# Regrouping layer 0's sixteen experts: from twelve tiles to eleven

## The edit

Layer 0's table has eleven tiles in place of twelve: places 0, 1, 2, 5, 6 and 7 alone at 128 rows, 3 with 15 and 4 with 14 at 96 and 32 rows, 8 to 10 with 13 to 11 at 64 rows each. `room` (rows of a place beyond 64), the tile number and the first row follow the new table, the bound on overflow tiles goes from 9 to 11, and the waits for the stores of result tiles count them by buffer, since layer 0 now has an odd number of tiles.

```diff
--- before.py
+++ after.py
@@ -40,11 +40,11 @@
 R_Q, R_K, R_V, R_G = 1408, 1792, 2176, 2560
 
 
-OV_MAX = [9, 6]
-
-ONE_EACH, PAIRED = [(2 + i, P) for i in range(6)], [((8 + i, 64), (15 - i, 64)) for i in range(4)]
+OV_MAX = [11, 6]
+
 TILE = [
-    [[(0, P)], [(1, P)]] + [[x] for x in ONE_EACH] + [list(x) for x in PAIRED],
+    [[(r, P)] for r in (0, 1, 2, 5, 6, 7)] + [[(3 + i, 96), (15 - i, 32)] for i in range(2)] +
+    [[(8 + i, 64), (13 - i, 64)] for i in range(3)],
     [[(0, 64), (1, 64)]] + [[(2 + i, 96), (15 - i, 32)] for i in range(3)] + [[(5 + i, 64), (12 - i, 64)] for i in range(4)],
 ]
 TILES = [len(x) for x in TILE]
@@ -468,6 +468,10 @@
         moe_gate = [Z[:, NT * IN_COLS - D * (2 - s):NT * IN_COLS - D * (1 - s)] for s in range(2)]
         rtmp = Z[:, 8192:NT * IN_COLS]
         rows = [Z[:, 1024 * i:1024 * (i + 1)] for i in range(5)]
+
+        def stores_before(l, parity):
+
+            return 16 * ((TILES_BEFORE[l] + 1 - parity) // 2)
 
         def overflow(eng, l, tile, ready):
 
@@ -1344,7 +1348,7 @@
                     act.wait_ge(ada_mm, job + 1)
                     A(ada_partial(job), ps[:, ada_bank(job), :], ACT.Copy).then_inc(ada_kept, 1)
                 moe(l)
-                overflow(act, l, ov_tile(l), lambda: act.wait_ge(y_out[1], 16 * TILES_BEFORE[l + 1] // 2))
+                overflow(act, l, ov_tile(l), lambda: [act.wait_ge(y_out[i], stores_before(l + 1, i)) for i in range(2)])
             for t in range(LT):
                 combine(1, (t,))
             for t in range(LT):
@@ -1751,7 +1755,12 @@
 
                     c = pl.shape[1]
                     if l == 0:
-                        return scalar(new(c), pl, 8.0, ALU.is_lt, 64.0, ALU.mult), None
+                        more = scalar(new(c), pl, 8.0, ALU.is_lt, 64.0, ALU.mult)
+                        t = new(c)
+                        for edge in (3.0, 14.0):
+                            fused(more, scalar(t, pl, edge, ALU.is_ge), -32.0, more, ALU.mult, ALU.add)
+                        fused(more, scalar(t, pl, 5.0, ALU.is_ge), 32.0, more, ALU.mult, ALU.add)
+                        return more, None
                     last = scalar(new(c), pl, 13.0, ALU.is_ge, 32.0, ALU.mult)
                     wide = scalar(new(c), pl, 5.0, ALU.is_lt, 32.0, ALU.mult)
                     first = scalar(new(c), pl, 2.0, ALU.is_lt, 32.0, ALU.mult)
@@ -1779,9 +1788,13 @@
                 lane, tile, row0 = new(uses), new(uses), new(uses)
                 more, last = room(pl)
                 if l == 0:
-                    scalar(tile, pl, -1.0, ALU.mult, 23.0, ALU.add)
+                    scalar(tile, pl, -1.0, ALU.mult, 21.0, ALU.add)
                     link(tt(tile, tile, pl, ALU.min))
-                    scalar(row0, pl, 12.0, ALU.is_ge, 64.0, ALU.mult)
+                    at_least = new(uses)
+                    for edge, add in ((3.0, 3.0), (5.0, -5.0), (8.0, 2.0)):
+                        fused(tile, scalar(at_least, pl, edge, ALU.is_ge), add, tile, ALU.mult, ALU.add)
+                    scalar(row0, pl, 11.0, ALU.is_ge, 64.0, ALU.mult)
+                    fused(row0, scalar(at_least, pl, 14.0, ALU.is_ge), 32.0, row0, ALU.mult, ALU.add)
                 else:
                     scalar(tile, pl, -1.0, ALU.mult, 16.0, ALU.add)
                     fused(tile, pl, -1.0, tile, ALU.add, ALU.min)
@@ -2178,7 +2191,7 @@
                 for e in range(TILES[l] - late, TILES[l]):
                     y_store(e)
                 for i in range(2):
-                    pool.wait_ge(y_out[i], 16 * TILES_BEFORE[l + 1] // 2)
+                    pool.wait_ge(y_out[i], stores_before(l + 1, i))
 
                 pool.wait_ge(y_zero, 16 * sum(OV_MAX[:l + 1]))
 
```

## The computation

```python
def _moe(h, w_router, b_router, w1, w3, w2):          # D_MODEL 1024, D_EXPERT 512, float32
    logits = jnp.einsum('btd,de->bte', h, w_router).astype(jnp.float32) + b_router.astype(jnp.float32)
    probs = jax.nn.softmax(logits, axis=-1)
...
    w, idx = lax.top_k(cand, TOP_K)                   # 2 of the 4 experts of the best group
    w = w / w.sum(-1, keepdims=True)
    gates = (jax.nn.one_hot(idx, N_EXPERTS, dtype=jnp.float32) * w[..., None]).sum(-2).astype(h.dtype)
    out = jnp.zeros_like(h)
    for e in range(N_EXPERTS):
        act = jax.nn.silu(h @ w1[e]) * (h @ w3[e])
        out = out + gates[..., e:e + 1] * (act @ w2[e])
    return out
```

## The kernel as it stood

| | before |
|---|---|
| median of 3 runs | 1366.4 us (1363.89 to 1371.6) |
| profiled execution | 1364.36 us, span 1362.6 us |
| TensorE matmul busy | 1077.2 us, 79% of the span |
| VectorE / ScalarE busy | 498.6 us / 363.9 us |
| chain that ended last | PE 54%, DMA 23%, DVE 12%, ACT 5% |
| transfers of expert weights | 96 of 2 MB |
| gathers into tiles | 20 (12 in layer 0, 8 in layer 1) |
| moved in all | 341.90 MB, mean 251 GB/s |

### One profiled run, no edit

One profiled execution on the slowest core, in us unless ns is written; L12 is line 12 of the kernel. 1 busy time (PEld: TensorE's weight loads), 2 busy tenths in 40 slices (PEclk: granted clock), 3 DMA queues, 4 the chain that ended last, 5 costly groups with the idle time before them and its releaser, 6 DMA issues.

```text
span 1362.6 us, 13705 instructions
## 1 busy us (share of the span) xinstructions
PE 1077.2 (79%) x5288; PEld 620.2 (46%) x5288; DVE 498.6 (37%) x1014; ACT 363.9 (27%) x707; POOL 119.0 (9%) x190
## 2 busy tenths in 40 slices
PE   2599999976999699999877279998577687778760
PEld 0178785632455355555332168876334232233220
DVE  2453466654555243333000563475544401000002
ACT  2242227553021033323100452245511001000001
POOL 1100003001101300000000200030000100000001
PEclk9799999988997799999998569998787699899995
DMA  9951328038416999999998832354034499999963
GB/s 326 383 168 62 123 67 290 17 120 309 174 70 258 378 351 357 342 359 354 428 427 334 289 134 71 124 171 155 5 124 165 162 420 428 426 428 428 427 260 123
DMA packets 73607, 341.90 MB, mean 251 GB/s; under 512 B 6420, under 2 KB 8499, under 8 KB 61244
## 3 DMA queue, kind: packets, MB, share of 16 engines
q1 hardware_dynamic: 55712, 284.18, 53.8%
q0 software_dynamic: 16960, 53.88, 11.1%
q10 hardware_dynamic: 864, 2.87, 0.6%
HBM read 326.07 MB, written 24.67 MB: 257 GB/s over the span
## 4 chain that ended last, share of the span: by engine, by line
PE 54%; DMA 23%; DVE 12%; ACT 5%; issue 3%; SPq 2%; POOL 1%; POOLq 0%; DVEq 0%; ACTq 0%
DMA sb_ring<-in_w_exp 17%; PE ps L856 16%; PE ps L789 6%; PE ps L631 5%; PE ps L632 5%; PE ps L633 5%; DVE sb_r L1367 3%; PE ps L576 2%; DVE sb_z L1367 2%; PE ps L697 2%; SPq L493 2%; PE ps L669 1%; DMA sb_ring<-in_w_ada 1%; PE ps L897 1%; PE ps L684 1%
## 5 line engine op out<-in xcount | busy, mean ns | idle before, releaser
L856 PE MATMUL ps<-sb_ring,sb_z 128*64 128x512 f32 (+2 forms) x1216 | 293.0, 614 | 37.6 <-DMA sb_ring<-in_w_exp 33.6
L856 PEld LDWEIGHTS ps<-sb_ring,sb_z 128*64 128x64 f32 (+2 forms) x1216 | 112.2, 143 | 200.9 <-issue 200.4
L631 PE MATMUL ps<-sb_win_hi,sb_h_hi 128*128 128x512 f32 (+3 forms) x368 | 142.9, 388 | 24.2 <-DVE sb_win_lo L1367 22.2
L632 PE MATMUL ps<-sb_win_lo,sb_h_hi 128*128 128x512 f32 (+3 forms) x368 | 141.2, 384 | 0.0
L633 PE MATMUL ps<-sb_win_hi,sb_h_lo 128*128 128x512 f32 (+3 forms) x368 | 140.8, 382 | 0.0
L897 PE MATMUL ps<-sb_ring,sb_r 128*64 128x512 f32 (+1 forms) x480 | 97.0, 675 | 33.6 <-DMA sb_ring<-in_w_exp 33.6
L1367 DVE TENSOR_TENSOR sb_win_lo<-sb_ring,sb_win_hi 128x512 fp32r<-128x512 f32 (+1 forms) x112 | 73.0, 671 | 119.6 <-ACT sb_win_hi L1086 119.6
L1086 ACT ACTIVATE sb_win_hi<-sb_ring 128x512 fp32r<-128x512 f32 (+1 forms) x112 | 66.9, 616 | 143.8 <-PE ps L633 143.7
L1860 DVE COPY sb_z<-ps 128x512 f32<-128x512 f32 x20 | 13.8, 692 | 229.9 <-PE ps L897 219.0
L631 PEld LDWEIGHTS ps<-sb_win_hi,sb_h_hi 128*128 128x128 f32 x368 | 72.6, 197 | 40.9 <-issue 19.4
L789 PE MATMUL ps<-sb_ring,sb_transposed 128*128 128x512 f32 x192 | 88.0, 616 | 3.9 <-ACT sb_transposed L1050 2.7
(11 more groups left out here) (209 smaller groups left out, 1315.1 us busy)
## 6 DMA issues: line engine op xcount, KB each, us to landing
sb_ring<-in_w_exp SPq DMA_DIRECT2D x96, 2048.0 KB, 18.0
sb_ring<-in_w_ada SPq DMA_DIRECT2D x24, 2048.0 KB, 12.4
sb_ring<-in_w_in SPq DMA_DIRECT2D x10, 2048.0 KB, 19.8
y_scratch<-sb_z POOLq DMA_DIRECT2D x20, 512.0 KB, 10.7
sb_ring<-in_w_out SPq DMA_DIRECT2D x4, 2048.0 KB, 10.1
y_scratch<-in_zeros POOLq DMA_DIRECT2D x15, 512.0 KB, 14.9
sb_z<-mod_scratch POOLq DMA_DIRECT2D x10, 512.0 KB, 5.9
sb_ring<-in_w_in SPq DMA_DIRECT2D x2, 1536.0 KB, 6.9
```

The lines of the kernel that those rows point to most:

```text
L631: mm(o, x_hi, w_hi[:, lo:hi], start=(k == 0), stop=False)
L632: mm(o, x_hi, w_lo[:, lo:hi], start=False, stop=False)
L856: last = mm(ps[at, m, :], xgT[n % 2][:, k, at], ring[:, blocks[half] % RING, k * F:(k + 1) * F], start=(k == 0), stop=(k == KD - 1))
```

## Measured

Change in run time: -0.74%.

| | before | after |
|---|---|---|
| median of 6 runs each | 1367.11 us | 1358.10 us (1352.97 to 1360.44) |
| ratio, 95% interval | | 0.9926 (0.9898 to 0.9953) |
| ratio when timed again, 95% interval | | 0.9932 (0.9903 to 0.9961) |
| profiled execution, span | 1364.36 us, 1362.6 us | 1359.97 us, 1358.2 us |
| gathers into tiles, weight transfers | 20, 96 | 19, 96 |

A forecast was written before the change was run, and what follows sets the result against it. Layer 0's expert stage was taken as bound by TensorE in single tiles and by expert weights in pairs. The exchange's -10.97 us plus 3.7 us of routing gave -7.3 us: 1359.0 us predicted, range 1352.5 to 1365.5.

The forecast's parts named there:

- Two single tiles less: Layer 0's expert stage: two steady TensorE-bound single tiles, 21.15 us each, leave the path, saving 42.30 us.
- One pair more: Layer 0's expert stage: one more steady pair, waiting for expert weights at 429 GB/s, adds 31.33 us.
- A pair of 96 and 32 rows costs what one of 64 and 64 costs: Layer 0's pairs: the row division should not matter, since the same weights move; no cost was forecast.
- three pieces: Layer 0's pairs: three pieces of 96 and 32 rows move the same weights as two of 64.
- The added routing arithmetic: Ahead of layer 0's expert stage: 20 small dependent VectorE operations cost about 4 us, 3.7 us of it on the path.
- the slack: Between the comparisons' end at 443.95 us and TensorE's slot-token matmuls at 444.27: only about 0.3 us.
- this delay: Start of layer 0's expert stage: moved 3.7 us later by the added operations, counted fully in the sum.
- The rival: Layer 0's expert stage: an overflow tile adds some 37 us, giving about 1396 us; chance of slower 0.11.

## Afterwards

### Why the prediction was right in its sum and off in some of its terms

The main cause of the gain is the exchange of two single-expert tiles, bound by TensorE, for one more pair, bound by the weight stream: inside the stage it saves 42.1 us and costs 29.9 us. The arithmetic added to the routing takes 4.7 us of that back. By the means of two profiles of each kernel the stage changed by -42.06 + 29.94 + 4.69 = -7.43 us; the timed ratio is 0.9926 (0.9898 to 0.9953), and 0.9932 (0.9903 to 0.9961) when timed again.

- **Two single tiles less, forecast 42.30 us: 42.1 us measured.** From the first tile's transposes to the first pair eight single tiles took 168.3 and 169.1 us before, six took 127.1 and 126.2 us after. Behind the first of them these tiles follow each other every 21.15 to 21.18 us in both kernels, with TensorE busy 17.82 of 18 us where that was read. With the weight stream at 345 GB/s there they leave part of the 429 GB/s unused that it reaches in pairs.
- **One pair more, forecast 31.33 us: 29.9 us measured.** That is from two profiles of each kernel. Over all profiles four pairs take 121.3 to 124.4 us to the last store (mean of three 122.6), five take 152.1 to 154.0 us (mean of four 152.9), a difference of 30.3 us, and six take 184.0 us (one profile). The forecast used a single period from one place in one profile, and the parts vary by up to 3.1 us between executions.
- **A pair of 96 and 32 rows costs what one of 64 and 64 costs, as was said.** With all five pairs at 64 and 64 rows and the same routing arithmetic (rows beyond 64 of two places are left out) the kernel had a ratio of 0.9922 to before, and the pairs took 152.10 us, against 152.26 and 153.35 us. The forecast spoke of three pieces where there are four, which changes nothing: the 64 matmuls of the one's first product take 7.08 us where the 32 of the other take 7.09, and in the pairs the chain waits for weights anyway.
- **The added routing arithmetic, forecast 3.7 us on the path: 4.7 us measured, with two errors against each other.** The operations cost 4.13 us, as forecast (about 4). But the slack was taken as 0.3 us, from the end of both comparisons that give each token its row, while TensorE needs only the first of the two to start the list for the gathers: in the changed kernel it starts 0.75 us after the first one began, with the second still running. In the old kernel the comparisons began at 442.66 and the list at 444.27, so the slack was 444.27 - (442.66 + 0.75) = 0.86 us. And the list's matmuls themselves, which the forecast held to be unchanged, grew from 1.91 to 3.14 us, and to 3.62 us in a second profile of the changed kernel, since TensorE now sits idle for 3.3 us ahead of them and the granted clock falls in that wait or while they run (0.59 and 0.50 over them, 1.00 before). Together that is 4.13 - 0.86 + 1.23 = 4.5 us, and 5.0 us in the second profile; the first tile in fact started 4.6 and 4.8 us later.
- **That this delay is paid, and not caught up, was right.** The twelve old tiles with nothing but the 20 operations added were 3.7 us slower (ratio 1.0027, 1.0004 to 1.0049). Eleven tiles of 64 and 64 rows without the operations, with rows beyond 64 of two places left out, were 13.9 us faster than before (0.9898, 0.9866 to 0.9929), with the operations 10.7 us (0.9922, 0.9893 to 0.9950). Six to eight TensorE-bound tiles stand behind the late start and keep their period. In single profiles the last store came 2.2 to 6.3 us later with the operations than without; the pairs' part alone differs by 3.1 us between two executions of one kernel.
- **That the stage's -7.4 us lies so near the forecast -7.3 us is in part luck.** The pair was 1.4 us cheaper than forecast and the routing 1.0 us dearer, which nearly cancel, and the two profiles of before differ by 3.9 us in the stage.
- **The rival didn't come,** an expert with more rows than its new, smaller place and so an overflow tile of some 37 us: the profile after has 19 gathers and 96 weight transfers, so every expert's rows fit the smaller places.
- **Not foreseen:** the spread outside the stage. Two executions of the changed kernel differ by 7.5 us behind the stage's last store, 6.3 us of it in the next projection, with TensorE's granted clock at 0.74 and at 1.00 in the same 20 us. The timed gain (about 10 us) lies above the stage's 7.4 us, which both intervals hold: 7.4 of 1366.4 us is a ratio of 0.9946. Whether the rest is more than spread is open.

The Trainium skill's page "VectorE: DVE Perf Modes", in the section on the TRN2 errata, says that operations on SBUF pay a fixed extra latency for each instruction, whatever their size. This trace agrees in that a small operation doesn't get cheaper in step with its size: one on 8 columns takes 0.17 us, on 16 columns 0.17 to 0.18 us, on 256 columns 0.42 to 0.43 us, and the 20 added ones cost 0.21 us each with their gaps. Of TensorE's clock the Trainium skill's page "TensorE: Matmul & The Clock Gate" says, in Part 1, that it has two levels, 1.2 and 2.4 GHz, set by how busy the engine has lately been. The rows agree: 1.00 while TensorE comes from work, 0.50 in the 12.7 us in which it waits for the first gather of the changed kernel.

### What to carry to other kernels

Where some tiles are bound by compute and others by the weight stream, price an exchange by the period of each kind, read in the stage itself: here two at 21.15 us against one at about 30 us, and a second exchange (ten tiles, with rows beyond 64 of four places left out) still brought 13.2 us. Then count the small dependent operations that the new bookkeeping adds ahead of the stage: 20 of them took back 4.7 us of the 12.1 us that the exchange brought inside the stage, and an experiment with the same operations at factor 0 prices them alone. A wait that opens on TensorE's path can also slow the work behind it, through the clock: here 16 small matmuls went from 1.91 to 3.14 and 3.62 us.

### Of the hardware, not expected

After a wait of 3.2 to 3.3 us the 16 small matmuls that make the gather list took 3.14 to 3.62 us instead of 1.91. In one such profile (eleven tiles of 64 and 64 rows with the added operations) they ran wholly at the lower level (windows: the wait, then the matmuls; PEclk is the seventh number behind the window, without the counts in brackets):

```profile
443.20:446.40 3.20, 0.00 (x0) 0.00 (x1) 2.83 (x13) 0.00 (x0) 0.00 (x0) 0.84 1.00 422
446.40:450.00 3.60, 3.60 (x16) 3.48 (x16) 0.80 (x3) 0.00 (x0) 0.00 (x0) 0.50 1.01 432
```

The first tile's first 32 matmuls, which follow the gather, took between 15.70 and 16.93 us over the eight profiles, and not by the added operations: 16.62 us without them and 15.95 us with them on the same eleven tiles. The granted clock over them was 0.82 in the slowest of these and 0.89 in the two fastest. When the clock comes back differs from execution to execution of one program; in the projection of the next layer this went with a difference of 6.3 us between two profiles of the changed kernel.
